# A feed-forward gate and up projection by seven block products, with the blocks' drain, early items and store waits changed as well

### Which function is being tuned?

```python
def first_block(...):
    for l in range(DEPTH):                       # DEPTH = 1
        ...
        x = x + merged @ w_out[l]                # stage "out1"
        h2 = _rms(x, norm2_g[l])
        x = x + (jax.nn.silu(h2 @ w_ffn_gate[l]) * (h2 @ w_ffn_up[l])) @ w_ffn_down[l]
                                                 # stages "up" and "down"; D_FF = 2816
    return x

def second_block(x, ...):
    h = x
    for layer in range(DEPTH_2):                 # DEPTH_2 = 2
        u = rmsnorm(h, norm_w[layer])
        if layer % 2 == 0:
            h = h + ssd_diffattn_mixer(u, ...)   # ends in @ even_w_out, stage "out2"
        else:
            h = h + hgrn2_mixer(u, ...)          # stage "hg", ends in @ odd_w_out, stage "out3"
    return rmsnorm(h, final_norm_w)
```

### Which lines change?

Stage up treats the weights of one chunk (now 128 gate and 128 up columns, 22 chunks) as two by two blocks: two halves of the 1024 features by gate and up. The feature rows are two by two blocks too: two halves of the features by two halves of the tokens. The product takes seven block products in place of eight, on four operand sums of the weights that GpSimd makes for every chunk, and four of the features (T1 to T4) that are made once at the end of stage out1, in a new function `reduce_tokens_seven`. A block product is 12 matmuls of the form of before. Splitting the weight operands moves from GpSimd (upper and rest) to ScalarE (upper) and VectorE (rest), six products ahead of TensorE. Besides, every block is made without GpSimd's drain, stage out3 gets two early items, loaded and split during the last head of stage hg, and the last stores of up, the second layer's attention and hg are awaited by the loads of the next stage and no longer at the end of their own block.

```diff
         zero = pl.sem("zeroed")
         made = pl.sem("made")
-        with nc.Block() as block:
+        with nc.Block(no_gpsimd_drain=True) as block:
             @block.gpsimd
             def _(pool):
                 pool.memset(ident[:, :], 0.0).then_inc(zero, 1)
...
+KH = KD // 2
+
+STATIONARY = {"P1": (0, 0), "P2": (KH, 0), "P4": (KH, P)}
+SUMS = ("P6", "P5", "P7", "P3")
+MOVING = {"P1": "B11", "P2": "B21", "P3": "B22", "P4": "T4", "P5": "T1", "P6": "T2", "P7": "T3"}
+
+
+def product_order(chunks):
+
+    order = [("P1", 0), ("P2", 0)]
+    for c in range(chunks):
+        order += [("P6", c), ("P5", c), ("P7", c)] + [("P1", c + 1)] * (c + 1 < chunks)
+        order += [("P4", c), ("P3", c)] + [("P2", c + 1)] * (c + 1 < chunks)
+    return order
+
+
+class SevenProducts:
+
+
+    READY = 5
...
+    def source(self, raw, name):
+        if name in STATIONARY:
+            k, n = STATIONARY[name]
+            return raw[:, k:k + KH, n:n + P]
+        return self.sums[:, SUMS.index(name), :, :]
+
+    def add(self, eng, raw, i):
+
+        a11, a12, a21, a22 = (raw[:, k:k + KH, n:n + P] for n in (0, P) for k in (0, KH))
+        s2, s1, s3, s4 = (self.sums[:, q, :, :] for q in range(4))
+        out, x, y, op = ((s3, a21, a11, ALU.subtract), (s2, a22, s3, ALU.add), (s1, a21, a22, ALU.add),
+                         (s4, a12, s2, ALU.subtract))[i]
+        return eng.tensor_tensor(out, x, y, op)
...
+                for stored, value in after:
+                    sp.wait_ge(stored, value)
...
+def reduce_tokens_seven(nc, tag, AT, W, res, out, g, begun, turns, X7):
...
+                def move_early(k):
+                    act.wait_ge(turned, k + 1)
+                    act.activation(feature(0, k), tokens(pT[:, k, :]), ACT.Copy, scale=gc[:, k:k + 1])
+                    act.activation(X7.moving(("B11", "B21")[k // KH], 0, k % KH), pT[:, k, :], ACT.Copy,
+                                   scale=gc[:, k:k + 1]).then_inc(early, 1)
+
+                def move_late(i):
+                    k = LATE[i]
+                    act.wait_ge(turned, KD + i + 1)
+                    act.activation(feature(1, k), tokens(pT[:, k, :]), ACT.Copy, scale=gc[:, k:k + 1]).then_inc(late, 1)
+                    if k >= KH:
+                        act.activation(X7.moving("B22", 0, k - KH), pT[:, k, :], ACT.Copy, scale=gc[:, k:k + 1]).then_inc(b22, 1)
+
+                def round_differences(j):
+                    for q, (n, p, k) in enumerate((("T1", 0, j), ("T3", 1, j), ("T2", 1, j + KH), ("T4", 0, j + KH))):
+                        act.wait_ge(made, 4 * j + q + 1)
+                        act.activation(tokens(X7.moving(n, 0, j)), feature(p, k), ACT.Copy).then_inc(t_hi, 1)
...
+                act.wait_ge(out_st[0], HT * DMA)
+                move_early(0)
+                move_early(1)
+                root_of(1)
+                for k in range(2, KD):
+                    move_early(k)
+                act.wait_ge(out_st[1], HT * DMA)
+                for i in range(KD):
+                    move_late(i)
+                    if i % 2 and i >= 3:
+                        round_differences(i // 2 - 1)
+                round_differences(KH - 1)
...
+                def lower(k):
+                    dve.wait_ge(early, k + 1)
+                    n = ("B11", "B21")[k // KH]
+                    dve.tensor_tensor(tokens(X7.moving(n, 1, k % KH)), feature(0, k), tokens(X7.moving(n, 0, k % KH)).bitcast(F32),
+                                      ALU.subtract).then_inc(early_lo, 1)
+
+                def differences(j):
+                    r11, r21, r12, r22 = feature(0, j), feature(0, j + KH), feature(1, j), feature(1, j + KH)
+                    dve.wait_ge(late, 2 * j + 2)
+                    dve.wait_ge(early_lo, KD)
+                    dve.tensor_tensor(r11, r12, r11, ALU.subtract).then_inc(made, 1)
+                    dve.wait_ge(made, 4 * j + 1)
+                    dve.tensor_tensor(r12, r12, r22, ALU.subtract).then_inc(made, 1)
+                    dve.wait_ge(made, 4 * j + 2)
+                    dve.wait_ge(b22_lo, j + 1)
+                    dve.tensor_tensor(r22, r22, r11, ALU.subtract).then_inc(made, 1)
+                    dve.wait_ge(made, 4 * j + 3)
+                    dve.tensor_tensor(r21, r21, r22, ALU.subtract).then_inc(made, 1)
+
+                def rest_of(j):
+                    for q, (n, p, k) in ((0, ("T1", 0, j)), (2, ("T2", 1, j + KH))):
+                        dve.wait_ge(t_hi, 4 * j + q + 1)
+                        dve.tensor_tensor(tokens(X7.moving(n, 1, j)), feature(p, k), tokens(X7.moving(n, 0, j)).bitcast(F32),
+                                          ALU.subtract).then_inc(t_lo, 1)
...
+                def rest_of(j):
+                    for q, (n, p, k) in ((1, ("T3", 1, j)), (3, ("T4", 0, j + KH))):
+                        pool.wait_ge(t_hi, 4 * j + q + 1)
+                        pool.tensor_tensor(tokens(X7.moving(n, 1, j)), feature(p, k), tokens(X7.moving(n, 0, j)).bitcast(F32),
+                                           ALU.subtract).then_inc(t_lo2, 1)
...
+                for j in range(KH):
+                    pool.wait_ge(b22, j + 1)
+                    pool.tensor_tensor(tokens(X7.moving("B22", 1, j)), feature(1, j + KH), tokens(X7.moving("B22", 0, j)).bitcast(F32),
+                                       ALU.subtract).then_inc(b22_lo, 1)
+                    if j:
+                        rest_of(j - 1)
+                rest_of(KH - 1)
+                pool.wait_ge(pre_sum, 4)
+                pool.wait_ge(t_lo2, 2 * KH)
...
+def swiglu_up(nc, tag, X7, Wg, Wu, hT, begun):
+
+    chunks = Wg.shape[1] // P
+    order = X7.order
+    at = {key: i for i, key in enumerate(order)}
...
+                for i, (name, c) in enumerate(order):
+                    x, y, z = (acc[:, c % 2, b, :] for b in range(3))
+                    if i >= F0:
+                        pe.wait_ge(split, i + 1 - F0)
+                    if name == "P1" and c >= 2:
+                        pe.wait_ge(h0, c - 1)
+                    if name == "P2" and c >= 2:
+                        pe.wait_ge(gate0_in, c - 1)
+                    if name == "P5" and c >= 2:
+                        pe.wait_ge(gate1_in, c - 1)
+                    if name == "P6":
+                        pe.wait_ge(p1_kept, c + 1)
+                    if name == "P7":
+                        pe.wait_ge(u2_kept, c + 1)
+                    if name == "P4":
+                        pe.wait_ge(u3_kept, c + 1)
+                    if name == "P3":
+                        pe.wait_ge(up1_in, c + 1)
+                    out = {"P2": y, "P5": z, "P3": z}.get(name, x)
+                    split_product(pe, out, lambda p, k: ws[i % R][:, p, k, :], lambda p, k: X7.moving(MOVING[name], p, k),
+                                  range(KH), start=name in ("P1", "P2", "P5"), skip=True).then_inc(summed, 1)
...
+                for i in range(F0, LEAD):
+                    round_operand(i)
+                for i, (name, c) in enumerate(order):
+                    x, y, z = (acc[:, c % 2, b, :] for b in range(3))
+                    if i + LEAD < len(order):
+                        round_operand(i + LEAD)
                     act.wait_ge(summed, i + 1)
-                    if i >= 2:
-                        act.wait_ge(gated, i - 1)
-                    act.activation(sil[:, i % 2, :], acc[:, i % 2, 0, :], ACT.Silu).then_inc(silu_done, 1)
-                    if i == chunks * G - 4:
+                    if name == "P1":
+                        if c:
+                            act.wait_ge(gate0_in, c)
+                        act.activation(p1[:, :], x, ACT.Copy).then_inc(p1_kept, 1)
+                    if name == "P2":
+                        act.wait_ge(gate0_in, c + 1)
+                        act.activation(gate0[:, :], gate0[:, :], ACT.Silu).then_inc(gate0_out, 1)
+                    if name == "P6":
+                        if c:
+                            act.wait_ge(gate1_in, c)
+                        act.activation(u2[:, :], x, ACT.Copy).then_inc(u2_kept, 1)
+                    if name == "P7":
+                        if c:
+                            act.wait_ge(up1_in, c)
+                        act.activation(u3[:, :], x, ACT.Copy).then_inc(u3_kept, 1)
+                    if name == "P3":
+                        act.wait_ge(gate1_in, c + 1)
+                        act.activation(gate1[:, :], gate1[:, :], ACT.Silu).then_inc(gate1_out, 1)
...
+                def split_operand(i):
+                    src, slot = operand(i)
+                    dve.wait_ge(rounded, i + 1 - F0)
+                    dve.tensor_tensor(slot[:, 1, :, :], src, slot[:, 0, :, :].bitcast(F32), ALU.subtract).then_inc(split, 1)
+
+                for i in range(F0, LEAD):
+                    split_operand(i)
+                for i, (name, c) in enumerate(order):
+                    x, y, z = (acc[:, c % 2, b, :] for b in range(3))
```

(126 more changed lines are left out.)

334 lines of the change are left out of this document (273 added, 61 removed).

### What does the profiler show before the change?

One profiled execution on the slowest core, in us unless ns is written; L12 is line 12 of the kernel. 1 busy time (PEld: TensorE's weight loads), 2 busy tenths in 40 slices (PEclk: granted clock), 3 DMA queues, 4 the chain that ended last, 5 costly groups with the idle time before them and its releaser, 6 DMA issues. The chain is left out here.

```text
span 4268.2 us, 52182 instructions
## 1 busy us (share of the span) xinstructions
PE 3883.0 (91%) x20468; PEld 3307.1 (77%) x20468; DVE 1998.7 (47%) x3328; ACT 1582.2 (37%) x2915; POOL 1449.9 (34%) x1179
## 2 busy tenths in 40 slices
PE   7799768799999999999999787769999999999888
PEld 6667546678888788787888676658889999999866
DVE  6579683423000023453122166752367767777523
ACT  3145544322000023322111157763354555545522
POOL 1422210134233144100122251104366666666343
PEclk9879889899999999999999898989999999999989
DMA  3222210563212064432343285736311111111054
GB/s 146 84 82 82 92 36 15 180 211 117 86 62 79 25 207 160 126 101 97 104 126 109 87 189 114 137 83 215 102 40 35 50 40 50 45 40 50 16 182 143
DMA packets 280704, 421.59 MB, mean 99 GB/s; under 512 B 41275, under 2 KB 173916, under 8 KB 279932
## 3 DMA queue, kind: packets, MB, share of 16 engines
q1 hardware_dynamic: 239356, 290.83, 21.9%
q0 software_dynamic: 38800, 123.23, 9.9%
q10 hardware_dynamic: 2304, 4.20, 0.3%
HBM read 302.04 MB, written 116.15 MB: 98 GB/s over the span
## 5 line engine op out<-in xcount | busy, mean ns | idle before, releaser
L119 PE MATMUL hg_acc<-l_first_ws,l_XT 128*128 128x256 f32 x2880 | 359.6, 285 | 0.0
L119 PEld LDWEIGHTS hg_acc<-l_first_ws,l_XT 128*128 128x128 f32 x2880 | 348.8, 192 | 0.0
L119 PE MATMUL hg_acc<-l_XT,hg_ws 128*128 128x512 f32 x1440 | 343.2, 394 | 0.0
L119 PEld LDWEIGHTS hg_acc<-l_XT,hg_ws 128*128 128x128 f32 x1440 | 266.9, 189 | 52.3
L119 PE MATMUL out_acc<-out_sw,out_sa 128*128 128x512 f32 x1248 | 290.3, 394 | 17.1 <-POOL out_sa L840 12.1
L119 PEld LDWEIGHTS out_acc<-out_sw,out_sa 128*128 128x128 f32 x1248 | 236.6, 190 | 68.5 <-issue 13.0
L119 PE MATMUL up_acc<-ffn_XT,ffn_first_ws 128*128 128x512 f32 x1152 | 263.8, 391 | 1.8 <-PEq L660 1.8
L3634 POOL TENSOR_TENSOR hg_DD<-hg_BB 128x256 f32<-128x256 f32 x224 | 173.9, 776 | 260.4 <-PE hg_pA L3397 133.4
L119 PEld LDWEIGHTS up_acc<-ffn_XT,ffn_first_ws 128*128 128x128 f32 x1152 | 217.4, 189 | 47.2 <-issue 2.0
L925 DVE TENSOR_TENSOR up_h<-up_acc,up_sil 128x512 f32<-128x512 f32 x44 | 30.4, 692 | 447.5 <-ACT up_sil L915 447.5
L3493 DVE TENSOR_TENSOR hg_DD<-hg_Q,hg_DD 128x256 f32<-128x256 f32 x224 | 204.6, 913 | 73.3 <-ACT hg_DD L3562 73.2
(11 more groups left out here) (526 smaller groups left out, 8361.3 us busy)
## 6 DMA issues: line engine op xcount, KB each, us to landing
l_first_raw<-in_odd_w_in SPq DMA_DIRECT2D x62, 512.0 KB, 5.2
down_first_w<-in_w_ffn_down SPq DMA_DIRECT2D x44, 512.0 KB, 4.0
out_first_w<-in_even_w_out SPq DMA_DIRECT2D x32, 512.0 KB, 4.6
out_first_w<-in_odd_w_out SPq DMA_DIRECT2D x32, 512.0 KB, 4.3
even_w<-in_even_w_in SPq DMA_DIRECT2D x7, 2048.0 KB, 10.1
l_first_raw<-in_even_w_in SPq DMA_DIRECT2D x6, 2048.0 KB, 10.0
da_first_X<-q_k_hi POOLq DMA_DIRECT2D x24, 512.0 KB, 8.3
da_first_X<-q_k_lo POOLq DMA_DIRECT2D x24, 512.0 KB, 14.1
```

The lines of the kernel that those rows point to most:

```text
L119: mm = pe.matmul(out, lhs(p, k), rhs(q, k), start=start and i == 0, stop=stop and i == n - 1)
```

### How fast was the old version?

| | before |
|---|---|
| median of 3 runs | 4270.45 us (4266.35 to 4272.66) |
| the profiled execution, its own time | 4269.93 us |
| its span | 4268.2 us |
| granted TensorE clock, mean | 0.949 |
| PE busy | 3883.0 us (91%), x20468 |
| DVE busy | 1998.7 us (47%) |
| ACT busy | 1582.2 us (37%) |
| POOL busy | 1449.9 us (34%) |

### Faster or slower?

New time over old: 0.9871, so faster.

The kernel after takes 4216.91 us (median of 4 runs, 4215.16 to 4228.49) beside 4271.56 us before (4 runs). The ratio is 0.9871, with a 95% interval of 0.9850 to 0.9892: about 1.3% faster. The profiled execution took 4216.34 us, with a span of 4214.6 us beside 4268.2.

The account below looks back on a forecast made before the run. The prediction took stage up to be bound by TensorE's matmuls. Its terms, -60 + 23 - 12 - 3 - 8, summed to -60 us, so 4210 us, with a range of 4190 to 4232 us.

Parts of the forecast that it names:

- Term 1: Stage up: seven products leave 1848 of 2112 matmuls at 0.2274 us each, 264 fewer: -60.0 us.
- Term 2: Inside stage up: ScalarE, VectorE and GpSimd need about 8, 8 and 9 us per 19.1 us chunk, so no wait.
- The forecast's way to a slower kernel: Stage up: VectorE and GpSimd exclude each other, TensorE waits 3.5 us in 22 chunks: +77 us, 4287 us; slower: chance 0.04.
- Term 3: End of out1: more ScalarE operations (+19 us) and 12 on GpSimd (22 us) make TensorE wait: +23 us.
- Term 4: Ahead of out3: TensorE's 12.1 us wait for the first item goes, as it is now early: -12 us.
- Term 5: Ahead of down: the 8.1 us wait loses store landing and drain, a longer last chain takes some back: -3 us.
- Term 6: Other stage borders: later store waits and missing drains, an estimate: -8 us.

### Why was the prediction right, and where it was off?

The prediction forecast 4210 us (4190 to 4232) for this rewrite of a feed-forward gate and up projection, which also drops GpSimd's drain from every block, loads items early and awaits stores late. The kernel took 4216.91 us, against 4271.56 before.

**There are two causes of about equal weight: fewer matmuls, and shorter waits at the borders between stages.** TensorE bounds the stage that does gate and up. Seven block products in place of eight take 1848 matmuls in place of 2112, and the stage went from 480.2 to 429.7 us between its first and last matmul; but the work that makes their operands lengthened TensorE's wait ahead of the stage from 1.8 to 26.9 us, so 25.4 us are left. TensorE's waits ahead of four later stages became 31.7 us shorter. With everything of the change except the seven products the kernel took 4249.31 us, beside 4270.08 before in the same comparison, 20.8 us less. The median of the whole change lies another 32 us lower, but not all of that is the products': of the 30.9 us between the two profiled executions the traces place 23 in the rewritten stages (50.5 less in the products, 26.0 more ahead of them, 1.4 more behind them), and 6.7 us ahead of them, in code that both kernels share.

**Term 1, fewer matmuls: forecast -60.0, measured -50.5.** This is the term that was mis-sized. The count was exact; the price was not. The prediction took 0.2274 us for each matmul that stays. But the feature operands had to be spread over tiles left from other stages, and a matmul on some of those took 233 ns, where all took 226.7 before. With nothing but unused bytes ahead of the tiles, so that moving and stationary tiles start at the same offset modulo 256 bytes, all seven products took 226.7 ns and the stage 422.3 us: 7.4 of the missing 9.5 us, 0.4 of it a wait for ScalarE in the first chunk that went as well. Of the other 2.1 us, about 1.3 are in the last chunk, where TensorE waits 0.9 us for ScalarE and no other chunk's products stand between dependent ones. The rest is at the stage's start, where after the longer wait ahead of it TensorE ran at its lower level for longer. The first microseconds of the stage before, and then after, with the granted clock as the third number from the right:

```profile
1005.30:1010.00 4.70, 4.68 (x14) 3.71 (x15) 0.00 (x0) 1.26 (x1) 0.00 (x0) 0.64 0.80 236
```

```profile
1032.70:1038.00 5.30, 5.27 (x13) 4.23 (x14) 0.00 (x0) 0.00 (x0) 0.00 (x0) 0.54 0.73 199
```

**Term 2, no waits inside the stage: held.** ScalarE, VectorE and GpSimd got 12, 11 and 5 operations a chunk. TensorE's waits on them add up to 1.3 us in 22 chunks. VectorE's splits of the operand sums were stretched by GpSimd, to 1.2 us from 0.69, and six products of lead hid it. The forecast's way to a slower kernel, 3.5 us of wait in each chunk, had its mechanism but never came near TensorE.

**Term 3, a longer end of the stage before: forecast +23, measured +25.1.** The size was about right and the engine wrong. The prediction counted 28 more ScalarE operations, 19 us, and 12 on GpSimd, warned that VectorE and GpSimd hold each other up, and added 23 us in all; VectorE's own operations, which set the length, it didn't count. In the window from 1005.5 to 1032.7 us VectorE is the engine that never rests:

```profile
1005.50:1032.70 27.20, 0.32 (x3) 0.13 (x2) 26.46 (x23) 13.68 (x24) 17.32 (x12) 0.59 0.00 0
```

(us; then busy us and instructions of PE, PEld, DVE, ACT, POOL; then the granted clock, DMA share and GB/s.) VectorE is busy for 26.46 of 27.20 us and ScalarE for 13.68. A VectorE subtraction of 512 columns took 0.69 us alone and about 1.7 us where GpSimd worked beside it. With GpSimd's 12 subtractions given to VectorE as well, each took 0.69 us and TensorE's wait fell from 26.9 to 22.0 us: the two engines took turns, and help from the second one made the end later. The Trainium skill, page "SBUF — State Buffer", section "Who interferes with whom", says that a VectorE instruction with two SBUF inputs contends with a GpSimd instruction that reads SBUF; the trace agrees, 0.69 against 1.7 us.

**Term 4, the last stage's first items loaded early: forecast -12, measured -10.4.** TensorE's wait ahead of the last output stage fell from 12.1 to 1.7 us. Where only the drains were dropped it stayed at 12.2, so the early items did it.

**Term 5, ahead of the down projection: forecast -3, measured -4.8** (8.1 to 3.3 us). The longer last chain of sum, silu and product was there, but the drain and the store's landing were worth more. With the drains alone dropped from the kernel before, the wait fell to 4.4 us; with the late store waits besides, and the old products, to 1.9; the seven products brought it back to 3.3.

**Term 6, the other borders: forecast -8, measured -16.5.** This was an estimate without rows, and half the true size. 7.0 us came ahead of the second output stage (8.2 to 1.2; the drain alone brought 3.9 of them), and 9.5 us ahead of the state-space stage (21.7 to 12.2), whose code and loads the change doesn't touch. There the last store of the stage before is issued just before the border, and GpSimd reached the next block 12.0 us after it with the drain and 2.7 us after it without. With the drains alone dropped from the kernel before, that wait fell to 12.1 us and the kernel took 4256.34 us beside 4270.08, 13.7 us less.

**What was not forecast: +3.5 us** over the rest of the program. Of these, 1.6 us are in the stage before gate and up, ahead of the wait (114.3 in place of 112.7 us; with the drains alone dropped it took 114.0), 1.1 in the down projection (263.4 in place of 262.3 us from first to last matmul), and 0.7 stood by the first matmul of the first output stage (891.5 in place of 890.8 us); the rest was not followed. An earlier lateness was larger and mostly made up again: the last gate matmul of the stage with masks and gates started 3.7 us late (474.0 in place of 470.3). The granted clock at the head of that stage rose to its upper level at 268.6 us before and at 279.8 after. In the five other kernels, all without drains and with the same code up to there (but for unused bytes in two), it rose between 270.4 and 286.8 us, and where it rose at 286.5 that matmul started at 477.9. So none of the six without drains had it as early as before, but the same code gave 279.8 and 286.5: the drains don't decide it alone, and what does stays open.

The total came out near the forecast because the errors cancel: 9.5 us too much for the matmuls, 2.1 too little for the end of the stage before and 3.5 unforeseen, against 8.7 us too little for the borders. So the sum owes part of its closeness to luck.

### What carries over to other kernels?

When a change takes matmuls away, count what is left at the pace of its own new tiles: note the start addresses of moving and stationary tiles, and look at the matmuls in a window of 100 us before and after. Price work moved to the end of a stage by the engine that is busy throughout, with VectorE and GpSimd in turns and not side by side where both read pairs of tiles in SBUF. And look at every block border where GpSimd issued a store last: in this kernel dropping the drain took 9.6 us of TensorE's idle time at one of them, and 3.7 and 3.9 us at two others.

### What did the runs show of the hardware?

- A matmul of 512 columns (fp32r, 128 by 128 stationary) took 226.7 ns from start to start where its moving and its stationary tile started at the same offset modulo 256 bytes, and 228.9 to 234.3 ns where they didn't, in four kernels and four stages. The addresses are worked out from the kernels' allocations, and the rule of 256 was read off these runs and not tested by one of its own. Unused bytes, 96 at the top of each partition, took one stage from 429.7 to 422.3 us. The Trainium skill, page "SBUF — State Buffer", section "Who interferes with whom", says that TensorE's two read ports, one for the moving operand and one for weight loads, are independent and that TensorE never waits on anyone. In the stage that the bytes made faster the other engines did as much work as without them, which agrees with the latter; but the measured pace depended on both operands' places together, and there the measurement decides.
- A VectorE subtraction with both inputs in SBUF took 0.69 us alone and up to 1.79 us beside GpSimd's subtraction, which took 1.3 to 1.7 us. Two engines that read SBUF in this way did less together than one alone.
- GpSimd's drain at a block's end, right behind the issue of a store (0.54 us), held the next block back by 9.3 us: GpSimd idled for 12.03 us with it and for 2.73 us where the drains alone were dropped.
- TensorE's clock rose to its upper level 18 us apart in two kernels that had been doing nearly the same work: from 246 to 268.6 us TensorE was busy for 18.2 us in the kernel before and for 18.0 us in that with all of the change but the seven products, at 0.50 in both; the first then had 1.00, and the second 0.50 until 286.5 us.
